# Projecting queries and gates between the attention steps of a hybrid decoder block, and long-halo values in its norm stage

## What was changed

The token-major projections and the three barriers go. Normalised tokens live in two tiles, own and halo. While the 32 tiles are normalised and transposed, values of the group with dilation 16 are projected from each. Then come all keys, with features on the partitions, and the other values. Queries and gates are projected during the attention: each step has its scores, one query job (512 tokens of a head, 16 matmuls) for a unit ahead, the value matmuls of the step before, and about two thirds of a gate job; the last 20 gate jobs follow the attention. Queries stay in SBUF. Gates go to DRAM as f32 before the sigmoid, which the branch stage applies; the attention's outputs go to DRAM and return behind its last step, and values are stored with all heads of a token block side by side. All ALiBi multiplications are on VectorE. The weights come as 1 MB pieces (f32 at the source) in the order of use, laid out so by the host, into 8 slots (12 for a while); every third piece is followed by one MLP slab of the copy to bf16.

```diff
-    norm_transpose_phase(xe, TEXT // 128, norm1_g, hT, B_hT, TEXT, "p0")
-    arena.reset(m_p0)
-    P.barrier(("pe", "act", "dve", "sp"))
...
-        nslab = IN_COLS // 512
...
-        for sl in range(nslab):
...
-    arena.reset(m_phase01)
-    P.barrier()
...
+    def fill(self):
+        while self.next < len(self.pieces):
+            src, n, allowed = self.pieces[self.next]
+            ok = [i for i in self.free if allowed is None or i in allowed]
+            if not ok:
+                return
+            sl = ok[0]
+            self.free.remove(sl)
+            t, b = self.slots[sl]
+            self.P.dma("pool", lambda e, t=t, n=n, src=src: e.dma_start(out=t[:, 0:n], in_=src), b, writes=[b])
+            self.where[self.next] = sl
+            self.next += 1
+            if self.after is not None:
+                self.after(self.next)
...
+STEPS, NG, TAIL, QLEAD = 160, 128, 20, 6
+def c_order():
+    first = [("q", i) for i in range(QLEAD)]
+    rows = []
+    done = 0
+    for s in range(STEPS):
+        q = [("q", s + QLEAD)] if s + QLEAD < STEPS else []
+        want = (s + 1) * (NG - TAIL) // STEPS
+        rows.append((q, [("g", i) for i in range(done, want)]))
+        done = want
+    jobs = list(first)
+    for q, g in rows:
+        jobs += q + g
+    jobs += [("g", i) for i in range(done, NG)]
...
+    pieces = [[w_in[i], 2048, None] for i in range(NPIECE)]
+    for n in range(NCH):
+        pieces.append([w_br[n][:, 0:1024], 1024, None])
+        pieces.append([w_br[n][:, 1024:3072], 2048, None])
+    for n in range(NCH):
+        pieces.append([w_out[n], 2048, None if n < 12 else (4, 5, 6, 7)])
...
+    def cache_one():
+        i = cache_next[0]
+        if i >= 32:
+            return
+        cache_next[0] += 1
+        P.dma("pool", lambda e: e.dma_start(out=(w1c if i < 16 else w2c)[i % 16],
+                                            in_=(w_ff1 if i < 16 else w_ff2)[i % 16]), B_cache, adds=[B_cache])
+    def after_piece(n):
+        if n > 12 and n % 3 == 0:
+            cache_one()
+    ld.after = after_piece
...
+    def va_job(sl, j):
+        wps = [ld.get(4 * sl + i) for i in range(4)]
+        lhs = [hsl(k, 128 * j, 128) for k in range(NCH)]
+        bi = vb[0] % 4
+        vb[0] += 1
+        v_block(lhs, [B_h[j]], wps, 4, 512, GA2, j, 512 * sl, bi)
...
+    LEAD = 4
+    norm_tile(0)
+    norm_tile(1)
+    transpose_tile(0)
+    for j in range(32):
+        if j + 2 < 32:
+            norm_tile(j + 2)
+        if j + 1 < 32:
+            transpose_tile(j + 1)
+        if j >= LEAD:
+            va_job(1, j - LEAD)
+        va_job(0, j)
+    ld.release(0, 1, 2, 3)
...
+    ld.add_slots(wx)
+    for j in range(32 - LEAD, 32):
+        va_job(1, j)
+    ld.release(4, 5, 6, 7)
...
+    def main_group(fns, reads, bi):
+        P.group("pe", fns[:6], reads=reads, writes=[bank[bi]])
+        flush_pend()
+        P.group("pe", fns[6:], reads=reads, writes=[bank[bi]])
...
+    def f_job(wp, t0, n, gsrc, gcol, dst, B_dst, shape2):
+        wt, wb = wp
+        bi = main_bank()
+        fns = [(lambda e, k=k: e.matmul(psum[bi][:, 0:n], lhsT=wt[:, 128 * k:128 * k + 128], rhs=hsl(k, t0, n),
+                                        start=(k == 0), stop=(k == NCH - 1))) for k in range(NCH)]
+        main_group(fns, [wb] + hbufs(t0, n), bi)
...
+        P.op("act", lambda e: e.activation(out=sq[es][:, 0:n], in_=psum[bi][:, 0:n], func=AF.Square),
+             reads=[bank[bi]], writes=[B_sq[es]])
+        def epilogue():
+            lo, cnt = mode["norm"]
+            b2 = lo + nctr[0] % cnt
+            nctr[0] += 1
+            P.group("pe", [lambda e: e.matmul(psum[b2][:, 0:n], lhsT=ones[:], rhs=sq[es][:, 0:n], start=True,
+                                              stop=True)], reads=[B_sq[es], B_ones], writes=[bank[b2]])
+            P.op("act", lambda e: e.activation(out=rb[er][:, 0:n], in_=psum[b2][:, 0:n], func=AF.Ln,
+                                               bias=128.0 * EPS), reads=[bank[b2]], writes=[B_rb[er]])
+            P.op("act", lambda e: e.activation(out=rb[er][:, 0:n], in_=rb[er][:, 0:n], func=AF.Exp, scale=-0.5),
+                 writes=[B_rb[er]])
+            src, r = psum[bi][:, 0:n], rb[er][:, 0:n]
...
+            P.op("dve", lambda e: e.scalar_tensor_tensor(out=dst, in0=src, scalar=gsrc[:, gcol:gcol + 1], in1=r,
+                                                         op0=ALU.mult, op1=ALU.mult),
+                 reads=[bank[bi], B_rb[er], B_gvs, cb2], adds=[B_dst])
+        pend.append(epilogue)
...
+    def load_v(u):
+        g, kv = units[u][0], units[u][1]
+        s = u % 2
+        src = vn[g.name]
+        cs = slice(128 * kv, 128 * kv + 128)
+        if g is GA2:
+            for jb in range(2):
+                full = src[16 * jb:16 * jb + 16].rearrange("b p c -> (b p) c").rearrange("(p r) c -> p r c", r=16)
+                P.dma("sp", lambda e, jb=jb, full=full: e.dma_start(out=Vt[s][:, 16 * jb:16 * jb + 16, :],
+                                                                   in_=full[:, :, cs]), B_Vt[s],
+                      reads=[B_vn[g.name]], **({"writes": [B_Vt[s]]} if jb == 0 else {"adds": [B_Vt[s]]}))
+        else:
+            P.dma("sp", lambda e: e.dma_start(out=Vt[s][:, 0:g.nblk, :], in_=src.rearrange("b p c -> p b c")[:, :, cs]),
+                  B_Vt[s], reads=[B_vn[g.name]], writes=[B_Vt[s]])
...
+    def scores(st_):
+        u, f = divmod(st_, 4)
+        g, _, _, is_b = units[u][:4]
+        s, q, p = u % 2, u % 3, st_ % 2
+        ent = blocks_of(g, f)
+        for role in range(2):
+            sb = 4 + role
+            fns = [(lambda e, j=j, qc=x[0], kb=x[1 + role], sb=sb: e.matmul(
+                psum[sb][:, 128 * j:128 * j + 128], lhsT=Kt[s][:, 128 * kb:128 * kb + 128],
+                rhs=Qt[q][:, qc:qc + 128], start=True, stop=True)) for j, x in enumerate(ent)]
+            P.group("pe", fns, reads=[B_Qt[q], B_Kt[s]], writes=[bank[sb]])
+            P.op("act", lambda e, sb=sb, role=role: e.activation(out=Pexp[p][:, 512 * role:512 * role + 512],
+                                                                in_=psum[sb][:, :], func=AF.Exp),
+                 reads=[bank[sb]], writes=[B_Pexp[p][role]])
...
+        for role, em in ((0, e_prev[0][2]), (1, e_cur)):
+            o = PT[p][:, 512 * role:512 * role + 512]
+            i0 = Pexp[p][:, 512 * role:512 * role + 512]
...
+            P.op("dve", lambda e, o=o, i0=i0, em=em: e.tensor_tensor(out=o, in0=i0, in1=em, op=ALU.mult),
+                 reads=[B_Pexp[p][role], B_E[s][1 - role]], writes=[B_PT[p][role]])
...
+    def pv(st_):
+        u, f = divmod(st_, 4)
+        g, _, _, is_b, slot, bj = units[u]
+        s, p = u % 2, st_ % 2
+        ent = blocks_of(g, f)
+        fns = []
+        for j, x in enumerate(ent):
+            for role in range(2):
+                fns.append(lambda e, j=j, vbk=x[3 + role], role=role: e.matmul(
+                    psum[6][:, 128 * j:128 * j + 128], lhsT=Vt[s][:, vbk, :],
+                    rhs=PT[p][:, 512 * role + 128 * j:512 * role + 128 * j + 128], start=(role == 0),
+                    stop=(role == 1)))
+        P.group("pe", fns, reads=[B_Vt[s]] + B_PT[p], writes=[bank[6]])
+        fns = [(lambda e, role=role: e.matmul(psum[7][:, :], lhsT=ones[:], rhs=PT[p][:, 512 * role:512 * role + 512],
+                                              start=(role == 0), stop=(role == 1))) for role in range(2)]
+        P.group("pe", fns, reads=[B_ones] + B_PT[p], writes=[bank[7]])
...
+    def main_job(kind, i):
+        key = (kind, i // 4)
+        wp = ld.get(piece_of[key])
+        tb = i % 4
+        if kind == "q":
+            u = i // 4
+            g, _, _, is_b = units[u][:4]
+            q = u % 3
+            f_job(wp, TOWN + 512 * tb, 512, gvs, 2 if is_b else 0, perm(Qt[q], g.d, g.Lq, 512 * tb, 512), B_Qt[q],
+                  g.d)
+        else:
+            n = i // 4
+            wt, wb = wp
+            bi = main_bank()
+            fns = [(lambda e, k=k: e.matmul(psum[bi][:, :], lhsT=wt[:, 128 * k:128 * k + 128],
+                                            rhs=hO[:, k, 512 * tb:512 * tb + 512], start=(k == 0),
+                                            stop=(k == NCH - 1))) for k in range(NCH)]
+            main_group(fns, [wb] + B_h[16 + 4 * tb:20 + 4 * tb], bi)
+            s = zctr[0] % 2
+            zctr[0] += 1
+            if s == 0:
+                P.op("act", lambda e: e.copy(out=zst[s][:], in_=psum[bi][:, :]), reads=[bank[bi]], writes=[B_zst[s]])
+            else:
+                P.op("dve", lambda e: e.tensor_copy(out=zst[s][:], in_=psum[bi][:, :]), reads=[bank[bi]],
+                     writes=[B_zst[s]])
+            P.dma("pool", lambda e: e.dma_start(out=gz[n, :, 512 * tb:512 * tb + 512], in_=zst[s][:]), B_zst[s],
+                  reads=[B_zst[s]], adds=[B_gz[n]])
...
+    for st_ in range(STEPS):
+        u, f = divmod(st_, 4)
+        scores(st_)
+        row, ng = per_step[st_]
```

(248 more changed lines are left out.)

995 lines of the change are left out of this document (313 added, 682 removed).

## The program it belongs to

```python
h = rmsnorm(x, norm1_g)
proj = h @ w_in                       # 15872 columns
# A: q, k, v of 3 groups x 8 heads x 128; dilations 1, 4, 16; window 128 * dilation
# B: 16 query heads on 2 key/value heads, window 128, a learned sink per head
qa, ka, qb, kb = rmsnorm(...)         # each over its head's 128 columns
outs, lses = dilated_group(...) for the 3 groups   # banded softmax attention with ALiBi
o_a = sum(softmax(lses over groups) * outs)        # 1024 columns
o_b = banded_attention(qb, kb, vb, sink)           # 2048 columns
merged = sigmoid(proj[gate_a]) * (o_a @ w_branch_a) + sigmoid(proj[gate_b]) * (o_b @ w_branch_b)
x = x + merged @ w_out
x = x + square(relu(rmsnorm(x, norm2_g) @ w_ff1)) @ w_ff2
```

## Baseline

| what | before |
|---|---|
| median of 3 timed runs | 5,203.35 us (5,197.19 to 5,274.3) |
| profiled execution, time | 5,200.17 us |
| its span on the slowest core | 5,198.4 us |
| TensorE busy | 4,778.5 us (92%) |
| VectorE, ScalarE, GpSimd busy | 1,222.2, 1,412.6, 446.1 us |
| chain that ended last | 86% TensorE, 4% ScalarE, 4% transfers |
| norm stage | to about 200 us |
| projections | to about 2,345 us |
| attention | to about 2,842 us |
| branch, output projection, MLP | to the end |

### One profiled run, no edit

How to read it: one execution, slowest core, us unless ns; L and a number is a source line. 1 busy time by engine, 2 the same in 40 slices (tenths; PEclk the granted TensorE clock), 3 DMA queues, 4 the chain that set the end, 5 groups by cost and what they waited for, 6 DMA issues and landing times.

```text
span 5198.4 us, 69196 instructions; the slowest of 8 cores (5177.3 to 5198.4 us)
## 1 busy us (share of the span) xinstructions
PE 4778.5 (92%) x24522; PEld 2428.8 (47%) x24522; DVE 1222.2 (24%) x1665; ACT 1412.6 (27%) x3613; POOL 446.1 (9%) x455
## 2 busy tenths in 40 slices
PE   1699999999999999995556999989999999999999
PEld 1445545654565454443444444434444444444444
DVE  3522222210111210006764433322112111101211
ACT  3555455530003421115578001321001001100100
POOL 0000000000000000006554000000000000000000
PEclk6699999999999999998888999999999999999999
DMA  9466566336635666755444557744554454465454
GB/s 203 141 98 98 98 99 98 70 70 104 102 73 91 108 103 109 122 94 181 158 148 131 88 88 143 187 159 152 187 179 162 162 190 167 148 194 177 155 177 152
DMA packets 278594, 697.27 MB, mean 134 GB/s; under 512 B 70896, under 2 KB 198896, under 8 KB 253424
## 3 DMA queue, kind: packets, MB, share of 16 engines
q0 software_dynamic: 142896, 421.54, 38.9%
q1 hardware_dynamic: 135360, 271.30, 15.8%
HBM read 736.15 MB, written 176.82 MB: 176 GB/s over the span
## 4 chain that ended last, share of the span: by engine, by line
PE 86%; ACT 4%; DMA 4%; issue 2%; DVE 2%; POOL 1%; ACTq 0%; DVEq 0%; SPq 0%; POOLq 0%
PE bank L987 17%; PE bank L1011 17%; PE bank L524 11%; PE bank L466 10%; PE bank L410 9%; PE bank L494 9%; PE bank L846 4%; PE bank L924 4%; DMA p0xt<-xe 2%; PE bank L842 2%; ACT Pexp L775 1%; PE bank L556 1%; POOL wring L781 1%; DVE oT L677 1%; PE bank L422 1%
## 5 line engine op out<-in xcount | busy, mean ns | idle before, releaser
L524 PE MATMUL bank<-wring,hT 128*128 128x512 bf16 x2688 | 613.7, 382 | 3.8 <-DVE stg L429 3.8
L987 PE MATMUL bank<-h2T,wring 128*128 128x512 bf16 x2752 | 601.3, 380 | 10.9 <-DMA wring<-w1c 10.9
L1011 PE MATMUL bank<-uT,wring 128*128 128x512 bf16 x2752 | 597.7, 379 | 0.0
L993 ACT ACTIVATE rt<-bank 128x512 f32<-128x512 f32 x256 | 152.8, 597 | 1406.5 <-PE bank L987 1406.5
L466 PE MATMUL bank<-wring,hT 128*128 128x512 bf16 (+1 forms) x2480 | 511.8, 370 | 4.2 <-DVE stg L429 4.2
L410 PE MATMUL bank<-hT,wring 128*128 128x512 bf16 (+1 forms) x2336 | 505.2, 370 | 2.5 <-DVE hT L323 2.5
L494 PE MATMUL bank<-hT,wring 128*128 128x512 bf16 x2048 | 442.2, 379 | 0.0
L524 PEld LDWEIGHTS bank<-wring,hT 128*128 128x128 bf16 x2688 | 341.4, 132 | 211.1 <-issue 12.5
L987 PEld LDWEIGHTS bank<-h2T,wring 128*128 128x128 bf16 x2752 | 270.1, 98 | 338.8 <-issue 16.4
L1011 PEld LDWEIGHTS bank<-uT,wring 128*128 128x128 bf16 x2752 | 269.3, 98 | 324.7
L466 PEld LDWEIGHTS bank<-wring,hT 128*128 128x128 bf16 x2480 | 301.8, 122 | 213.6 <-issue 6.7
(11 more groups left out here) (98 smaller groups left out, 4131.6 us busy)
## 6 DMA issues: line engine op xcount, KB each, us to landing
wring<-w1c POOLq DMA_DIRECT2D x43, 2048.0 KB, 9.4
wring<-w2c POOLq DMA_DIRECT2D x43, 2048.0 KB, 11.0
wring<-w_in POOLq DMA_DIRECT2D x31, 2048.0 KB, 22.6
wringx<-w1c POOLq DMA_DIRECT2D x21, 2048.0 KB, 9.4
wringx<-w2c POOLq DMA_DIRECT2D x21, 2048.0 KB, 11.0
w1c<-w_ff POOLq DMA_DIRECT2D x16, 2048.0 KB, 37.7
p0xt<-xe SPq DMA_DIRECT2D x32, 1024.0 KB, 7.6
w2c<-w_ff POOLq DMA_DIRECT2D x16, 2048.0 KB, 37.6
```

Source lines behind the costliest of these rows:

```text
L524: fns.append(lambda e, k=k, lhs=lhs, bi=bi: e.matmul(psum[bi][:, :], lhsT=lhs, rhs=wt[:, k * 512: k * 512 + 512], start=(k == 0), stop=(k ...
L987: fns = [(lambda e, k=k, ci=ci, bi=bi, wt=wt, tsl=tsl: e.matmul(psum[bi][:, :], lhsT=wt[:, 512 * k + 128 * ci:512 * k + 128 * ci + 128], r ...
L993: P.op("act", lambda e, bi=bi, rs_=rs_: e.activation(out=rt[rs_][:], in_=psum[bi][:, :], func=AF.Relu), reads=[bank[bi]], writes=[B_rt[rs_]])
L1011: fns = [(lambda e, j=j, bi=bi, wt=wt: e.matmul(psum[bi][:, :], lhsT=wt[:, 128 * j:128 * j + 128], rhs=uT[:, j, :], start=(j == 0), stop=( ...
```

## Expected

TensorE's work was taken to bound the first 2,842 us: 2,352 us of work plus 45 for the start and 60 for waits make 2,457, plus 2,356 for the rest: about 4,815 us, between 4,730 and 4,950.

## Measured

New time over old: 0.9286, so faster.

The changed kernel takes 4,827.2 us (median of 4 runs, 4,824.5 to 4,837.67) against 5,202.35 us before: ratio 0.9286, 95% interval 0.9267 to 0.9304. In the mean of the eight cores a span is 4,804.0 us (all four runs) against 5,188.0 (the profiled execution before). The first four experiments ran on another chip, where one die (four of the eight cores) often ran at a lowered clock and the kernel before took 5,226.83 us at best, but where a core of a die that was spared took 5,187.7 us in the mean, as here, so for each of them a loss is given by the ratio to the kernel before on that chip and by the mean span of a core against 4,804.0 us, both without the slowed executions.

What follows compares the result with a forecast made beforehand.

Steps and rivals of the forecast that it cites:

- TensorE's work ahead of the branch stage: Up to the branch stage: 9,296 projection matmuls 2,006 us, norm matmuls 66, attention's own matmuls 245, transposes 35; together 2,352 us.
- 45 us for the start: Kernel start: x and four weight pieces must land before the first projection, and the clock starts low; 45 us.
- 60 for waits: Attention's 160 steps: TensorE waits because one bank each holds output and denominators; 60 us.
- 2,356 us for the rest: From 2,842 us to the end: branch, output projection and MLP stay dense, nothing shrinks; about 2,356 us.
- 301 us predicted (45 + 221 + 35): Start and norm stage: 45 us start, 221 for 1,024 long-halo value matmuls, 35 for transposes.
- 823 us predicted: Keys and other values: 3,664 matmuls at 0.216 us and 146 norm matmuls with ones, without waits; 823 us.
- 1,334 us predicted (994 + 35 + 245 + 60): Attention with last gates: query and gate matmuls 994 us, norm matmuls 35, attention's own matmuls 245, waits 60.
- at most 773 us of work: VectorE in the attention: 315 us plus at most 293 from GpSimd and some 165 of evictions, against about 1,275; no limit.
- 165 us for those of queries and gates together: VectorE in the attention: evictions of query and gate projections take some 165 us.
- 169 MB and 133 GB/s: Transfers in the attention: weights and their cache 69 MB, keys and values 54, gates and outputs 46; nearer a limit than VectorE.
- The feared way to a slower kernel: Attention: 256-byte value pieces hold queues to 95 GB/s; stage 1,780 us, kernel about 5,320; slower by over 2%: 0.02.

Runs made afterwards that it cites:

- The first four experiments: Against the changed kernel: long-halo values behind norm stage, 0.9384; queries and 108 gate jobs ahead of attention, 0.9824; all gates behind attention, 0.9331; first two edits together, 1.0019.
- both moves undone: Changed kernel with long-halo values behind the norm stage, and all queries and 108 gate jobs ahead of the attention; ratio 1.0019 to the kernel before.

## Review

### Why the prediction was right, and which terms were off

The main cause: TensorE's idle time in the norm stage and between the attention's steps is filled with projections that had run by themselves. With both moves undone and the rest of the change kept, the kernel takes 1.0019 times (0.9924 to 1.0114) what it took before, and a core 5,229.5 us in the mean; with both it takes 0.9286 times, and a core 4,804.0 us, where the kernel before needed 5,188.0. Queries and gates are about four fifths of the gain: put ahead of the attention they cost 331 us of a core's mean span (280 us by the ratios to the kernel before), and the attention by itself then lasts 548 us with TensorE 301.9 us busy at a granted clock of 0.85. The attention of the kernel before took some 500 us by itself, with two output banks in place of one; how much of the 48 us between is the bank's is not shown. The long-halo values are the other fifth: computed behind the norm stage they delay the first key projection by 88 us (295.5 to 383.7 on one core), and cost 86 us of the mean span (51 us by the ratios). Not all of the gain is idle time: with nothing beside them the norm stage's 512 transposes take 59.7 us, with the values between them 36.2.

The prediction counted TensorE's work ahead of the branch stage at 0.216 us a matmul, added 45 us for the start and 60 for waits, got 2,457 us and with 2,356 us for the rest about 4,815. The stages, on the slowest core:

- **Start and norm stage: 301 us predicted (45 + 221 + 35), 296.5 measured.** The prediction put the start down to the transfers of x and weights. In the trace VectorE waited 30.6 us for a load of 2 KB that landed 28.2 us after its issue, and TensorE began at 34.8 us. Without that wait, the small operation on the load put behind the norm stage, the transposes began at 17.6 to 19.6 us on the eight cores, and the keys still at 292.7 to 296.5 (294.6 to 297.2 with it). So the transfers, at a share of 0.97 in the first 50 us, did hold the start, as predicted; from 100 us on TensorE itself sets the pace (busy for 195.3 of the 196.5 us to the end of the stage).
- **Keys and the other values: 823 us predicted (3,664 matmuls and 146 with ones, of which there were 154), 867 measured, to 1,163.5 us.** This term was too small by 44 us. It held no waits: TensorE waited 28.7 us for the tiles in which values stand ready to be stored, because each of the four is free only when its store has landed (VectorE and ScalarE waited 88.3 and 83.7 us for such stores in all), and from 1,050 to 1,165 us it worked 86.8 us of 115 at a granted clock of 0.87. Another 6.2 us it waited for squares from ScalarE.
- **Attention with the last gates: 1,334 us predicted (994 + 35 + 245 + 60), 1,336 measured.** The sum is right, by luck in part, and the reason for the 60 us is wrong. They were meant for the one bank each that holds output and denominators, but with a projection between the steps TensorE waited 4.6 us for the output bank; with no projection there, 189.1 us (117.8 + 71.3). The waits that did come were 24.5 us at the start, where ScalarE stood behind a load of the ALiBi table that took 24.5 us, and 36.9 us for loads of keys and values. With smaller ones they make 80 us, so the work took about 1,256 us and not 1,274, which hides most of the 20 us of waits that the sum lacked.
- **Branch stage to the end: 2,356 us predicted, 2,336.3 measured** on a span of 4,836.1. About 13 us is what the kernel gained there. The other 6 us were a wait before: the prediction let the stage begin at 2,842 us, where the kernel before still waited 6.39 us for the first branch weights, and counted that wait as work that stays.

The two misses, 44 us in the keys and values and 20 behind, have opposite signs, and so have the two inside the attention, so the total is better than its terms. That TensorE's work sets the time of both stages was right.

VectorE was predicted no limit, with at most 773 us of work in a stage of 1,275. It worked 683.1 us of 1,335. The multiplications cost less than assumed, 683 to 715 ns each where GpSimd had taken 1,328 and VectorE, with GpSimd at the same work beside it, 967; whether the two had hindered each other was not tried. The query evictions cost more: 160 of them took 232.0 us, 1,450 ns each in the mean, where the prediction had allowed 165 us for those of queries and gates together. A query of a dilated group is written with its tokens permuted, which takes some 2,500 ns and not 750.

Transfers were predicted at 169 MB and 133 GB/s; the trace has 167.46 MB and 133 GB/s. The feared way to a slower kernel was values in pieces of 256 bytes. They were there, 111,504 packets under 512 bytes in the stage, and they are slower: 544 KB of values landed in 7.7 us where 544 KB of keys took 5.3. But they did not hold the queues to 95 GB/s, the loads are issued a unit ahead, and TensorE waited for values 25.4 us in all. The Trainium skill, page "DMA: Bandwidth & Descriptors", section Specifications, asks for at least 512 B a transfer for line rate; the trace agrees in direction, by a factor of 1.45 here.

Gates between the steps were hardly needed for cover: with all gates behind the attention the ratio was 0.9331 (0.9222 to 0.9441) against 0.9286, not far from a mere move of work. The difference is 23 us by the ratios and 62 by the mean span of a core; its cause stays open.

### What to carry to other kernels

When a stage leaves TensorE idle for a chain of other engines' work, and dense matmuls that depend on nothing in it run elsewhere, add up TensorE's work of both at the rate of a dense stage and check the other engines and the transfers against the new, longer stage; that count was right to within 0.3% here in the sum, with terms up to 44 us off that cancelled. One dense job a step was nearly enough, and it hid a single PSUM output bank: TensorE waited 4.6 us for it, and 189 us without the job. New weight pieces, layouts and missing barriers gained nothing in sum while the idle stages stayed.

### What the runs showed of the hardware that was not expected

- A VectorE write of 128x512 bf16 with neighbouring elements far apart takes 3.3 times as long: 2,495 ns for the keys of the dilated groups, 750 ns for the same operation with contiguous output. These are the keys of dilation 16 (with eight writes of dilation 4) and, without dilation, of the last heads (min/median/max ns):

```profile
L504 DVE SCALAR_TENSOR_TENSOR kst<-bank,gvec,rb x72: 2491/2495/2506, 303.1 to 563.7; 128x512 bf16<-128x512 f32 x72
...
L504 DVE SCALAR_TENSOR_TENSOR kst<-bank,gvec,rb x50: 349/750/752, 821.6 to 983.9; 128x512 bf16<-128x512 f32 x40, 128x128 bf16<-128x128 f32 x10
```

  The Trainium skill, page "SBUF — State Buffer", section "Door 1: The DMA port swizzle", says that SBUF is accessed in lines of 16 bytes and that each access to a new line pays. The trace agrees, and adds the price for this operation.
- A load of 2 KB took 28.2 us to land when it was issued behind 4 MB of x and gains on the same queue, with weights on the other, and it held an engine that works in order. Taking that engine off it bought 16 us at the first instruction (34.8 to 18.8 us on one core) and at most 4.5 us a stage later, on any of the eight cores.
